# Who forms the low part of the expert weights: VectorE alone, or VectorE and GpSimd

### What does this kernel compute?

```python
def moe_swiglu(h, w_router, w1, w3, w2):
    ...
    logits = (t @ w_router).astype(jnp.float32)
    top_vals, top_idx = lax.top_k(logits, TOP_K)
    top_w = jax.nn.softmax(top_vals, axis=-1)
    ...
    for e in range(N_EXPERTS):
        out = out + gates[:, e:e + 1] * swiglu_2(t, w1[e], w3[e], w2[e])
```

### Which lines change?

In the expert stage VectorE forms only columns 0 to 767 of the low part of each half, and GpSimd forms columns 768 to 1023 of it with the same subtraction. GpSimd signals its part on a new semaphore. TensorE waits for it ahead of the first matmul that reads those columns, and SyncE waits for it as well before it loads a raw slot again.

```diff
+DVE_COLUMNS = 768
...
+        experts = [j for j, (n, _) in enumerate(self.halves) if stream[n][0].startswith("exp_")]
+        self.shared = {j: i + 1 for i, j in enumerate(experts)}
+        self.w_end_ready = sem("weights_ends_ready")
...
         k.dve.wait_ge(k.w_hi_ready, j + 1)
-        k.dve.tensor_tensor(lo, raw_half(k, j), hi.bitcast(F32), ALU.subtract).then_inc(k.w_ready, 1)
+        end = HALF if j not in k.shared else DVE_COLUMNS
+        k.dve.tensor_tensor(lo[:, 0:end], raw_half(k, j)[:, 0:end], hi[:, 0:end].bitcast(F32), ALU.subtract)\
+            .then_inc(k.w_ready, 1)
...
             for k2 in range(2):
+                if k2:
+                    k.pe.wait_ge(k.w_end_ready, k.shared[j])
...
             for c in range(2):
+                if c:
+                    k.pe.wait_ge(k.w_end_ready, k.shared[j])
...
     mixer_gpsimd(k, 1)
+    for j in k.shared:
+        hi, lo = k.weights(j)
+        k.pool.wait_ge(k.w_hi_ready, j + 1)
+        k.pool.tensor_tensor(lo[:, DVE_COLUMNS:HALF], raw_half(k, j)[:, DVE_COLUMNS:HALF], hi[:, DVE_COLUMNS:HALF].bitcast(F32),
+                             ALU.subtract).then_inc(k.w_end_ready, 1)
...
                 k.sp.wait_ge(k.w_ready, k.half[before_name, before_i, 1] + 1)
+                if k.half[before_name, before_i, 1] in k.shared:
+                    k.sp.wait_ge(k.w_end_ready, k.shared[k.half[before_name, before_i, 1]])
```

More of the change, by code:

```diff
@@ L624, in down_tensor @@
         k.pe.wait_ge(k.w_ready, j + 1)
+        if j in k.shared:
+            k.pe.wait_ge(k.w_end_ready, k.shared[j])
         k.pe.wait_ge(*tr.hidden.at((f, i, b, "lo")))
@@ L2878, in last_down @@
         k.pe.wait_ge(k.w_ready, halves[1] + 1)
+        k.pe.wait_ge(k.w_end_ready, k.shared[halves[1]])
         k.pe.wait_ge(*ve.at(("hidden", last)))
```

### Where does the old version spend its time?

How to read it: one execution, slowest core, us unless ns; L and a number is a source line. 1 busy time by engine, 2 the same in 40 slices (tenths; PEclk the granted TensorE clock), 3 DMA queues, 4 the chain that set the end, 5 groups by cost and what they waited for, 6 DMA issues and landing times.

```text
span 2722.2 us, 43581 instructions
## 1 busy us (share of the span) xinstructions
PE 2631.7 (97%) x17668; PEld 2296.2 (84%) x17668; DVE 2057.6 (76%) x2961; ACT 1614.8 (59%) x2394; POOL 226.7 (8%) x229
## 2 busy tenths in 40 slices
PE   8999999999899999999999898999999999999998
PEld 7998889889787779999899896888888888888887
DVE  6667676676754557668655686999999999999995
ACT  5556455555332225553555535888878778787884
POOL 1102000000011118001510020000000000000000
PEclk9999899999999999999999998999999999999998
DMA  7553245455331124553455432999999999999991
GB/s 273 186 186 110 92 171 186 172 197 185 105 107 64 64 100 180 183 181 104 147 184 184 141 128 98 381 370 349 369 358 375 347 352 372 350 371 355 371 366 73
DMA packets 84605, 604.91 MB, mean 222 GB/s; under 512 B 9400, under 2 KB 9528, under 8 KB 12016
## 3 DMA queue, kind: packets, MB, share of 16 engines
q1 hardware_dynamic: 82016, 594.05, 59.6%
q10 hardware_dynamic: 2032, 4.85, 0.5%
q0 software_dynamic: 352, 3.15, 0.3%
HBM read 600.96 MB, written 1.05 MB: 221 GB/s over the span
## 4 chain that ended last, share of the span: by engine, by line
PE 88%; DVE 9%; ACT 2%; issue 1%; DMA 0%; ACTq 0%; DVEq 0%
PE bank L428 87%; DVE arena L2266 2%; DVE weights_lo L418 2%; PE bank L2858 1%; DVE arena L1200 1%; ACT weights_hi L410 1%; DVE rstd L479 1%; DMA x_T<-in_x 0%; DVE x_T L734 0%; DVE arena L2289 0%; DVE arena L555 0%; DVE arena L1202 0%; ACT x_T L546 0%; PE bank L1869 0%; DMA raw_weights<-in_ffn_w_up 0%
## 5 line engine op out<-in xcount | busy, mean ns | idle before, releaser
L418 DVE TENSOR_TENSOR weights_lo<-raw_weights,weights_hi 128x1024 fp32r<-128x1024 f32 x816 | 1002.3, 1247 | 388.3 <-ACT weights_hi L410 383.2
L410 ACT CAST weights_hi<-raw_weights 128x1024 fp32r<-128x1024 f32 x816 | 849.2, 1049 | 322.4 <-PE bank L428 307.9
L428 PE MATMUL bank<-source,weights_hi 128*128 128x512 f32 (+1 forms) x3040 | 877.0, 356 | 42.2 <-DVE weights_lo L418 17.3
L428 PE MATMUL bank<-source,weights_lo 128*128 128x256 f32 x2400 | 682.6, 284 | 0.0
L428 PEld LDWEIGHTS bank<-source,weights_hi 128*128 128x128 f32 x3040 | 542.2, 194 | 129.2 <-issue 28.3
L428 PEld LDWEIGHTS bank<-source,weights_lo 128*128 128x128 f32 x2400 | 463.8, 193 | 0.1
L418 DVE TENSOR_TENSOR weights_lo<-arena,weights_hi 128x1024 fp32r<-128x1024 f32 x278 | 335.8, 1223 | 33.7 <-ACT weights_hi L410 30.8
L410 ACT CAST weights_hi<-arena 128x1024 fp32r<-128x1024 f32 x278 | 292.1, 1053 | 56.0 <-PE bank L428 39.1
L428 PE MATMUL bank<-weights_hi,source 128*128 128x512 f32 (+1 forms) x1024 | 308.9, 385 | 3.4 <-issue 2.8
L428 PE MATMUL bank<-hidden_hi,weights_hi 128*128 128x256 f32 x912 | 258.3, 283 | 0.0
L428 PE MATMUL bank<-hidden_lo,weights_hi 128*128 128x256 f32 x912 | 258.1, 283 | 0.0
(11 more groups left out here) (317 smaller groups left out, 3386.1 us busy)
## 6 DMA issues: line engine op xcount, KB each, us to landing
raw_weights<-in_exp_in SPq DMA_DIRECT2D x134, 1024.0 KB, 5.1
arena<-in_exp_in SPq DMA_DIRECT2D x90, 1024.0 KB, 5.3
raw_weights<-in_exp_w SPq DMA_DIRECT2D x67, 1024.0 KB, 5.1
arena<-in_exp_w SPq DMA_DIRECT2D x45, 1024.0 KB, 5.2
raw_weights<-in_ffn_w_down SPq DMA_DIRECT2D x44, 1024.0 KB, 4.9
raw_weights<-in_ffn_w_up SPq DMA_DIRECT2D x43, 1024.0 KB, 4.9
raw_weights<-in_ffn_w_gate SPq DMA_DIRECT2D x42, 1024.0 KB, 4.9
raw_weights<-in_dense_w SPq DMA_DIRECT2D x33, 1024.0 KB, 4.8
```

The costliest lines, as they stand in the source:

```text
L410: k.act.copy(k.weights(j)[0], raw_half(k, j)).then_inc(k.w_hi_ready, 1)
L418: k.dve.tensor_tensor(lo, raw_half(k, j), hi.bitcast(F32), ALU.subtract).then_inc(k.w_ready, 1)
L428: return k.pe.matmul(dst, lhsT, rhs, start=start, stop=stop, skip_group_check=shared)
```

### How long did it take before?

| what | value |
|---|---|
| median of 3 runs | 2720.09 us (2718.87 to 2720.14) |
| profiled execution, its own time | 2723.67 us |
| its span | 2722.2 us |
| TensorE busy in the span | 2631.7 us (97%) |
| VectorE busy | 2057.6 us (76%) |
| ScalarE busy | 1614.8 us (59%) |
| GpSimd busy | 226.7 us (8%) |
| chain that ended last, TensorE's share | 88% |

### What was expected?

The prediction took TensorE to bound the expert stage (959.79 of 960 us busy). Some 180 us of VectorE relief, off that path and mostly taken back by contention, summed to 0 us: 2721 us, range 2715 to 2734 us.

### Did it help?

Slower: a run takes 0.58% more time than it did.

The kernel became slower: 2735.18 us median of 4 runs (2734.52 to 2736.16) against 2719.48 us, also of 4 (2718.32 to 2720.14), a ratio of 1.0058 with a 95% interval of 1.0041 to 1.0076. That is 15.7 us; the forecast was 2721 us, 2715 to 2734 us.

The account below looks back on a forecast made before the run.

Parts of the forecast that it names:

- A faster VectorE alone buys next to nothing, as TensorE bounds the stage: Expert stage: TensorE is busy 959.79 of 960 us, VectorE 893.88, so relieving VectorE alone gains next to nothing.
- About 0.3 us goes from each half: VectorE's subtractions, expert stage: a quarter of 1223 ns goes from each of 672 halves, some 180 us of VectorE time.
- GpSimd's contention takes back 0.24 us, so VectorE's piece will be 1.16 us: VectorE's 768 columns beside GpSimd's 256, expert stage: 0.92 + 0.24 = 1.16 us, hardly less than before.
- TensorE goes on as it did, as VectorE is close behind but not ahead: Expert stage: relief mostly taken back, TensorE's pace unchanged, sum 0 us, give or take a few us.
- The strongest way to slower is a GpSimd piece longer than the 1.45 us of a half, or a late one now and then that TensorE meets as a stall: GpSimd's expert-stage pieces: at 1.6 us each, 100 us added, about 2820 us; chance of over 0.2% slower 0.30.
- milder form: Expert stage: a late GpSimd piece now and then stalls TensorE, 2730 us or so; no chance of its own given.

### Why was the prediction wrong?

The main cause of the slowdown: GpSimd's subtraction holds up VectorE's by more than the columns that it takes over are worth. VectorE's piece shrank from 1024 to 768 columns and grew from 1223 to 1280 ns; with GpSimd writing zeros instead of subtracting, the same 768 columns took 957 ns and the slowdown was gone (ratio 0.9999). VectorE, at 93% busy before, became busier, and where it has extra work between experts TensorE now waits for it: 11.75 of the 12.70 us lost in the expert stage lie in 20 of the 111 intervals between its steps, those of the turns between experts and of the picking and gathering of tokens.

- *A faster VectorE alone buys next to nothing, as TensorE bounds the stage* was right. With VectorE's piece at 957 ns and at 715 ns the ratios were 0.9999 and 0.9997.
- *About 0.3 us goes from each half* was right as far as columns go: 1223 less 957 is 0.27 us. (672 halves at 0.27 us make the "some 180 us" of the prediction; at 0.3 us they would be 202.) The 0.92 us that it put down for the 768 columns alone measured 0.96.
- *GpSimd's contention takes back 0.24 us, so VectorE's piece will be 1.16 us* is the step that failed. It took back 0.32 us: the piece was 1.28 us on average, and with all 1024 columns left on VectorE the cost was 0.38 us. The sign of the net effect hangs on this: 0.24 is less than 0.27, and 0.32 is more. The size was read from one row, where a subtraction ran 1.54 us beside narrow GpSimd operations, as if the two slowed each other by a share, 0.31 us over about 1.3 operations. The starts and ends in that stretch say something else:

```profile
1231.69 0.73 POOL L2365 TENSOR_TENSOR arena<-arena 128x256 f32<-128x256 f32 x1
1231.96 1.54 DVE L418 TENSOR_TENSOR weights_lo<-raw_weights,weights_hi 128x1024 fp32r<-128x1024 f32 x1 [0.85 <-ACT weights_hi L410]
```

GpSimd's operation had 0.46 us to go when VectorE started, and VectorE took its 1.23 us and 0.31 more: it waited for the rest of one operation. What the wait costs hangs on how much is left, and here VectorE came late. In the changed kernel VectorE's pieces follow close on each other and GpSimd's piece stands waiting behind each. Then 0.67 us of it are left when the next VectorE piece starts, which takes 1.49 us for 0.96 alone. This met 313 of 671 pieces; with those that met less the average is 0.32 us.

- *TensorE goes on as it did, as VectorE is close behind but not ahead* failed with it, and had a gap of its own: 93% is a mean over 112 steps. In the two steps of the turn between experts VectorE was already busy for 16.83 of 16.83 us, and lived off the lead that it had gained in plain steps. With 0.06 us more on each piece a plain step still fitted (8.30 of 8.41 us), but the turn did not. This is why 12.7 us are lost in the stage, and neither 0 nor a hundred.
- *The strongest way to slower is a GpSimd piece longer than the 1.45 us of a half, or a late one now and then that TensorE meets as a stall* named the wrong engine. The piece took 1.39 us on average, not the 1.17 of the prediction, and some 0.73 us of that is its own work, the rest its wait for VectorE. When no matmul waited for it the expert stage lost the same 12.8 us, with the same stalls in the same steps. The forecast of this milder form, 2730 us, came near the time, from a cause that the runs exclude.

The Trainium skill, SBUF — State Buffer, section "Who interferes with whom", states that a VectorE instruction with two inputs in SBUF contends with a GpSimd instruction that reads SBUF, and not with one that only writes it. The traces agree: 957 ns beside a memset, 1280 ns beside a subtraction. The section "Summary: rules for kernel authors" of the same page of the Trainium skill says that for such a pair the second to issue fully blocks until the first finishes. The traces agree: in the changed kernel a VectorE piece that started ahead of GpSimd's took 0.96 us, as alone, and GpSimd's ended 0.6 us behind it, and the VectorE pieces that started with 0.67 us of a GpSimd piece to go took 1.49 us, 0.53 us more. The overlap by which the wait is shorter than what was left, 0.14 us, is measured here. GpSimd's recorded 1.39 us is not the price, as its own wait is in it.

### What carries over to other kernels?

Before work is moved to an engine that holds up the one it relieves, set the price per piece against the columns saved: here 0.27 us were saved and 0.32 us were paid. Read the price from starts and ends of single operations, not from a mean: who came first, and how much of the other was left. The busier the relieved engine is, the more of each GpSimd piece it meets, from 0 to 0.53 us here. A recorded time can hold a wait: GpSimd's 1.39 us were 0.73 us of work. A mean busy share of 93% says little; look at the steps in which the relieved engine has its extra work, since there it was at 100%, and the growth beyond its small lead went straight into the bounding engine's wait. And where that engine does not bound the stage, even a free relief (957 for 1223 ns) returns nothing.

### What did the runs show of the hardware?

- Two subtractions with both inputs in SBUF take turns. The one that starts second waits for the first, and its recorded time has the wait in it. With 0.67 us of a GpSimd piece to go, VectorE's 768 columns took 1485 ns for 957 alone; that is 0.14 us less than what was left.
- GpSimd's 256 columns took 0.73 us with no VectorE subtraction beside them. Started behind one, they ended 0.60 us after it, and 128 columns 0.32 us after it. So the mean recorded time of the same 256 columns was 1206 ns beside a VectorE with 512 columns, 1387 beside 768, and 1676 beside 1024.
- The mean price for VectorE did not go by GpSimd's columns alone: 256 of them cost 0.38 us beside 1024 columns, 0.32 beside 768 and an estimated 0.02 beside 512 (715 ns for 691, from 1.04 ns a column), and 128 cost 0.08 us beside 896.
- GpSimd's memset of 256 columns (313 ns) cost VectorE nothing.
